# Three tiles mixed ahead of the first FFN, the mixer four tiles ahead through DRAM

**Profiler page.** One profiled execution on the slowest core, in us unless ns is written; L12 is line 12 of the kernel. 1 busy time (PEld: TensorE's weight loads), 2 busy tenths in 40 slices (PEclk: granted clock), 3 DMA queues, 4 the chain that ended last, 5 costly groups with the idle time before them and its releaser, 6 DMA issues.

```text
span 1383.8 us, 26778 instructions; the slowest of 8 cores (1374.2 to 1383.8 us)
## 1 busy us (share of the span) xinstructions
PE 1289.6 (93%) x8738; PEld 859.2 (62%) x8882; DVE 715.0 (52%) x1909; ACT 514.3 (37%) x1123; POOL 357.9 (26%) x360
## 2 busy tenths in 40 slices
PE   5893479999999999999999999999999999999996
PEld 1462246666767676766667676767676766767674
DVE  1357323646546564646474655556465646455421
ACT  0111212535344343425253534434352535353321
POOL 1010113443333323222222222232222222222231
PEclk9885668999999999999999999999999999999998
DMA  9999985899979686644445453535354443544353
GB/s 224 292 282 236 203 168 77 142 174 150 190 153 197 129 196 147 189 123 142 148 122 165 126 153 122 168 108 164 118 173 126 140 153 120 157 135 121 118 176 105
DMA packets 89755, 219.03 MB, mean 158 GB/s; under 512 B 5906, under 2 KB 6162, under 8 KB 85780
## 3 DMA queue, kind: packets, MB, share of 16 engines
q1 hardware_dynamic: 72180, 174.16, 41.2%
q0 software_dynamic: 17440, 43.16, 21.5%
HBM read 235.29 MB, written 25.17 MB: 188 GB/s over the span
## 4 chain that ended last, share of the span: by engine, by line
PE 90%; DMA 4%; DVE 3%; issue 2%; ACT 0%; SPq 0%; DVEq 0%; POOL 0%; ACTq 0%; POOLq 0%
PE ps L593 32%; PE ps L472 31%; PE ps L452 8%; PE ps L426 4%; PE ps L416 4%; PE ps L432 4%; DMA fc_sb<-wada 2%; PE ps L401 2%; PE ps L494 1%; DMA fc_sb<-wadb 1%; PE ps L488 1%; DVE fc_sb L905 1%; DMA fc2buf<-w_fc 1%; PE ps L440 1%; DVE xb L905 1%
## 5 line engine op out<-in xcount | busy, mean ns | idle before, releaser
L593 PE MATMUL ps<-hP,fc_sb 128*128 128x256 bf16 x4096 | 489.9, 275 | 4.2 <-ACT hP L618 4.2
L379 POOL TENSOR_TENSOR hid<-rl 128x512 bf16<-128x512 f32 x256 | 273.6, 1069 | 794.2 <-ACT rl L708 788.7
L472 PE MATMUL ps<-fc2buf,hid 128*128 128x512 bf16 x1936 | 468.3, 381 | 7.2 <-POOL hid L379 0.8
L593 PEld LDWEIGHTS ps<-hP,fc_sb 128*128 128x128 bf16 x4096 | 402.3, 99 | 92.3 <-issue 7.0
L472 PEld LDWEIGHTS ps<-fc2buf,hid 128*128 128x128 bf16 x2048 | 200.5, 98 | 194.0 <-issue 9.3
L708 ACT ACTIVATE rl<-ps 128x512 f32<-128x512 f32 x256 | 153.5, 600 | 389.3 <-PE ps L593 386.5
L452 PE MATMUL ps<-w_out_sb,yT 128*128 128x512 bf16 x496 | 118.3, 388 | 8.4 <-DVE tmp L860 7.4
L618 ACT ACTIVATE hP<-ps,mc 128x128 bf16<-128x128 bf16 x256 | 92.9, 467 | 60.8 <-PE ps L401 51.2
L452 PEld LDWEIGHTS ps<-w_out_sb,yT 128*128 128x128 bf16 x512 | 50.7, 99 | 70.9 <-issue 14.3
L673 ACT ACTIVATE junk<-ps 128x512 bf16<-128x512 f32 x64 | 38.2, 597 | 145.4 <-PE ps L452 145.4
L757 DVE TENSOR_SCALAR hP<-ps,mc 128x128 bf16<-128x128 bf16 x256 | 67.5, 336 | 44.1 <-PE ps L401 43.0
(11 more groups left out here) (95 smaller groups left out, 1007.5 us busy)
## 6 DMA issues: line engine op xcount, KB each, us to landing
fc2buf<-fc2s SPq DMA_DIRECT2D x200, 512.0 KB, 4.4
fc2buf<-w_fc POOLq DMA_DIRECT2D x56, 512.0 KB, 8.0
xb<-x SPq DMA_DIRECT2D x16, 1024.0 KB, 8.0
out<-xb SPq DMA_DIRECT2D x32, 512.0 KB, 6.5
fc_sb<-wada SPq DMA_DIRECT2D x12, 1024.0 KB, 38.0
fc_sb<-wadb SPq DMA_DIRECT2D x11, 1024.0 KB, 21.9
fc_sb<-w_fc POOLq DMA_DIRECT2D x4, 2048.0 KB, 24.7
fc2s<-fc2buf SPq DMA_DIRECT2D x16, 512.0 KB, 7.5
```

What stands on the lines that cost most here:

```text
L379: e.tensor_tensor(out=hid[:, jp % 3, :], in0=rl[:, jp % 2, :], in1=rl[:, jp % 2, :], op=ALU.mult).then_inc(S["g_hid"], 1)
L472: ins = e.matmul(ps[:, 2 * s + hf, :], lhsT=hid[:, jp % 3, jj * T + s * 128:jj * T + (s + 1) * 128], rhs=fc2buf[:, sl, jj, hf * 512:(hf + ...
L593: ins = e.matmul(ps[:, FB[jp % 2], jj * T:(jj + 1) * T], lhsT=fc1_sb[:, fc1_home(jp // 4), k, (j % 8) * 128:(j % 8 + 1) * 128], rhs=h2T[:, ...
```

**Timings so far.**

- time, median of 3 (us): 1386.69
- profiled execution: time / span of the slowest core (us): 1385.53 / 1383.8
- spans of the 8 cores (us): 1374.2 to 1383.8
- TensorE busy: 1289.6 us, 93%
- VectorE busy: 715.0 us, 52%
- ScalarE busy: 514.3 us, 37%
- GpSimd busy: 357.9 us, 26%
- chain that ended last: TensorE / DMA / VectorE: 90% / 4% / 3%
- HBM read / written: 235.29 / 25.17 MB

**Task.**

```python
def reference(x, c, w_ada, b_ada, ...):
    mod = jax.nn.silu(c) @ w_ada + b_ada
    shift1, scale1, gate1, shift2, scale2, gate2 = [
        m[:, None, :] for m in jnp.split(mod, N_MOD, axis=-1)]
    h = rms_norm(x, norm1_pre) * (1.0 + scale1) + shift1
    z = h @ w_in                                     # 1024 -> 1536
    y_a = spatial_gating(z[..., : 2 * D_A], ...)     # gelu, layer norm, 128x128 per chunk
    y_b = multiscale_pool(z[..., 2 * D_A:], ...)     # trailing windows 2, 4, 8, 16
    mix = jnp.concatenate([y_a, y_b], axis=-1) @ w_out
    x = x + gate1 * rms_norm(mix, norm1_post)
    h = rms_norm(x, norm2_pre) * (1.0 + scale2) + shift2
    f = jnp.square(jax.nn.relu(h @ w_fc1)) @ w_fc2   # 1024 -> 4096 -> 1024
    return x + gate2 * rms_norm(f, norm2_post)
```

**Modification.** The mixers of tiles 0, 1 and 2 stand ahead of the first FFN, with the first norm of tile 3; the third sum (gate2) moves there too. The FFN of tile 0 has the rest of tile 3's mixer and all of tile 4's between its steps. From then on the FFN of tile i carries the mixer of tile i+4, so the last four FFNs carry none. The mixer has a buffer of x of its own (x of tile 2 lies in two of the slabs); from tile 2 on its result is stored to DRAM and loaded again into one of two buffers for the FFN. Stage 6 is split into 6, 7 and 9, and the mixers ahead of the loop alternate between two pairs of PSUM banks. VectorE makes all three sums as before, over other staging places. The tile in which a slab of `w_fc2` is written back becomes a table, and of `w_fc1` the last two quarters are loaded after the third sum.

```diff
+PRE = 3
+AHEAD = 4
+
+WB = (3, 2, 4, 1, 3, 2, 4, 3, 3, 2, 4, 1, 3, 2, 4, 4)
+
+STEADY = {3: (1,), 4: (3,), 5: (4,), 6: (5,), 7: (6, 9, 7), 9: (8,), 11: (10,), 12: (11,)}
+NORM2 = {13: 13, 14: 14, 15: 15}
+
+FIRST = {0: ((3, 5),), 1: ((3, 6), (3, 9), (3, 7)), 3: ((3, 8),), 4: ((3, 10), (3, 11)), 8: ((4, 1),), 9: ((4, 3), (4, 4)),
+         10: ((4, 5), (1, 13)), 11: ((4, 6), (4, 9), (4, 7), (1, 14)), 12: ((1, 15),), 13: ((4, 8),), 14: ((4, 10), (4, 11))}
...
+def stages(i, jp, nt):
+
+    if i == 0:
+        return FIRST.get(jp, ())
+    mixed = tuple((i + AHEAD, m) for m in STEADY.get(jp, ())) if i + AHEAD < nt else ()
+    return mixed + (((i + 1, NORM2[jp]),) if jp in NORM2 and i + 1 < nt else ())
+
+
+def mixed_by(i, nt):
+
+    return min(i + AHEAD + 1, nt)
+
+
+def ffns_before(t):
+
+    return max(t - AHEAD, 0)
+
+
+def banks(t, m):
+
+    if t == 1 or (t == 3 and m == 4):
+        return FB
+    return MB
...
-        def xs(slot, s):
-            return xb[:, slot, s * 1024:(s + 1) * 1024]
+        def xs(i, s):
+
+            return xb[:, i % 2, s * 1024:(s + 1) * 1024]
+
+        def xm_tile(t):
+
+            if t < 2:
+                return xb[:, t, :]
+            if t == 2:
+                return fc2buf[:, 2:4, :, :].rearrange("p a j n -> p (a j n)").bitcast(F32)
+            return xb[:, 2, :]
...
-        PAIR_HOME = ((4, 5, 6, 7), (0, 1, 2, 3), (8, 2, 3, 2))
+        PAIR_HOME = ((4, 5, 6, 7), (0, 1, 2, 3), (1, 2, 3, 0))
...
-            e.dma_start(out=out_d[at:at + 128, :], in_=xs(i % 3, s)).then_inc(S["st_x%d" % (i % 3)], 16)
-
-        def sp_x_load(e, i):
-            if i >= 3:
-                e.wait_ge(S["st_x%d" % (i % 3)], 32 * (i // 3))
-            elif i == 2:
-                e.wait_ge(S["p_red"], 3)
-            e.dma_start(out=xb[:, i % 3, :].rearrange("p (s d) -> p s d", s=2),
-                        in_=rows2(x_d, i)).then_inc(S["l_x%d" % (i % 3)], 16)
+            e.dma_start(out=out_d[at:at + 128, :], in_=xs(i, s)).then_inc(S["st_x%d" % (i % 2)], 16)
+
+        def sp_x_load(e, t):
+
+            if t > PRE:
+
+                e.wait_ge(S["st_m%d" % ((t - 1) % 6)], 32 * spills(t - 1))
+            e.dma_start(out=xm_tile(t).rearrange("p (s d) -> p s d", s=2), in_=rows2(x_d, t)).then_inc(x_sem(t)[0], 16)
+
+        def spills(t):
+
+            return t // 6 + (1 if t % 6 >= 2 else 0)
+
+        def sp_spill(e, t, s):
+
+            if 2 <= t < NT:
+                e.wait_ge(S["d_res"], 4 * t + 2 * s + 2)
+                at = t * T + s * 128
+                e.dma_start(out=x2s_d[at:at + 128, :], in_=xm(t, s)).then_inc(S["st_m%d" % (t % 6)], 16)
+
+        def sp_x2_load(e, i):
+
+            if 2 <= i < NT:
+                e.wait_ge(S["st_m%d" % (i % 6)], 32 * spills(i))
+                e.wait_ge(S["st_x%d" % (i % 2)], 32 * (i // 2))
+                e.dma_start(out=xb[:, i % 2, :].rearrange("p (s d) -> p s d", s=2),
+                            in_=rows2(x2s_d, i)).then_inc(S["l_x%d" % (i % 2)], 16)
...
+            elif slot > 0:
+                e.wait_ge(S["d_unit"], 8 + 2 * slot + 2)
+            else:
+                e.wait_ge(S["p_red"], 2)
...
+                        sp_x2_load(e, i + 1)
+                    if i == 0:
+                        if jp == 0:
+                            sp_spill(e, 2, 0)
+                            sp_spill(e, 2, 1)
+                        if jp in (5, 6):
+                            sp_spill(e, 3, jp - 5)
+                        if jp == 7:
+                            sp_x_load(e, 4)
+                        if jp == 15:
+                            sp_spill(e, 4, 0)
+                    elif jp in (13, 14):
+                        sp_spill(e, t, jp - 13)
                 sp_slab(e, 16 * i + 18)
                 sp_slab(e, 16 * i + 19)
+                if i == 0:
+                    sp_spill(e, 4, 1)
+                if t + 1 < NT:
+                    sp_x_load(e, t + 1)
...
-            if c < 3:
-                e.wait_ge(S["p_red"], 1 if c < 2 else 2)
-            else:
-                e.wait_ge(S["d_unit"], 24)
+            e.wait_ge(S["p_red"], 1 if c < 2 else 3)
...
-            for n in range(9, 11):
-                pe_ada(e, n)
+            pe_mix(e, 0, 7)
+            pe_ada(e, 9)
+            pe_ada(e, 10)
+            pe_mix(e, 1, 4)
             e.wait_ge(S["a_wsp"], 1)
             pe_mix(e, 0, 8)
             pe_ada(e, 11)
+            pe_mix(e, 1, 5)
             e.wait_ge(S["l_wout"], 16)
             pe_mix(e, 0, 10)
             pe_mix(e, 0, 11)
+            pe_mix(e, 1, 6)
+            pe_mix(e, 2, 4)
+            pe_mix(e, 1, 7)
             pe_late(e, 0)
+            pe_late(e, 1)
+            pe_mix(e, 2, 5)
+            pe_mix(e, 1, 8)
+            pe_mix(e, 2, 6)
+            pe_mix(e, 1, 10)
+            pe_mix(e, 1, 11)
+            pe_mix(e, 2, 7)
             pe_mix(e, 0, 15)
-            pe_late(e, 1)
+            pe_late(e, 2)
+            pe_mix(e, 2, 8)
+            pe_mix(e, 3, 4)
+            pe_mix(e, 2, 10)
+            pe_mix(e, 2, 11)
...
-                    if n == 3:
-                        pe_late(e, 2)
-                    if n == 4:
-                        e.wait_ge(S["d_gp"], 6)
-                    if i + 1 < NT:
-                        pe_mix(e, i + 1, jp)
+                    for t, m in stages(i, jp, NT):
...
+            dve_mix(e, step, 0, 9)
+            dve_mix(e, step, 0, 7)
             for n in range(8, 11):
                 dve_ada(e, n)
+            dve_mix(e, step, 1, 1)
+            dve_mix(e, step, 1, 3)
+            dve_mix(e, step, 1, 4)
             dve_mix(e, step, 0, 8)
             dve_ada(e, 11)
-            dve_late(e, 0, range(8))
+            dve_mix(e, step, 1, 5)
             e.wait_ge(S["d_gp"], 4)
             dve_mix(e, step, 0, 10)
             dve_mix(e, step, 0, 11)
-            dve_late(e, 1, range(4))
+            dve_mix(e, step, 1, 9)
+            dve_late(e, 0)
+            dve_mix(e, step, 2, 1)
+            dve_mix(e, step, 2, 3)
+            dve_mix(e, step, 2, 4)
+            dve_mix(e, step, 1, 7)
+            dve_late(e, 1)
+            dve_mix(e, step, 2, 5)
+            dve_mix(e, step, 1, 8)
+            dve_mix(e, step, 1, 10)
+            dve_mix(e, step, 1, 11)
+            dve_mix(e, step, 2, 9)
+            dve_modulation(e, 1)
+            dve_mix(e, step, 2, 7)
+            dve_late(e, 2)
             dve_mix(e, step, 0, 13)
             dve_mix(e, step, 0, 14)
-            dve_late(e, 1, range(4, 8))
-            dve_modulation(e, 1)
             e.wait_ge(S["d_mc"], 4)
             dve_mix(e, step, 0, 15)
+            dve_mix(e, step, 2, 8)
+            dve_mix(e, step, 3, 1)
+            dve_mix(e, step, 3, 3)
+            dve_mix(e, step, 3, 4)
+            dve_mix(e, step, 2, 10)
+            dve_mix(e, step, 2, 11)
+            dve_gate2(e)
             for i in range(NT):
                 for jp in range(16):
-                    if i + 1 < NT and (jp > 1 or i == 0):
-                        dve_mix(e, step, i + 1, jp)
-                    if i == 0 and jp == 2:
-                        dve_late(e, 2, range(8))
-                    if i == 0 and jp == 3:
-                        e.wait_ge(S["l_g2"], 16)
-                        e.wait_ge(S["p_red"], 3)
-                        for hf in range(2):
-                            cols = slice(hf * 512, (hf + 1) * 512)
-                            e.tensor_tensor(out=gp2[:, cols], in0=ps[:, MB[hf], :], in1=gp2[:, cols],
-                                            op=ALU.mult).then_inc(S["d_gp"], 1)
-                    if jp == 14 and i + 2 < NT:
-                        dve_mix(e, step, i + 2, 1)
+                    for t, m in stages(i, jp, NT):
+                        dve_mix(e, step, t, m)
```

More of the change, by code:

```diff
@@ L291, in sync_program @@
             e.dma_start(out=Bt[:].rearrange("p h t -> p (h t)"), in_=bspb_d[:, :]).then_inc(S["l_bt"], 16)
-            e.dma_start(out=bada_row(0), in_=bada_d[:, 0:1024]).then_inc(S["l_ba0"], 16)
+            e.dma_start(out=fc2buf[0:1, 0:2, :, :].rearrange("p a j n -> p (a j n)").bitcast(F32),
+                        in_=bada_d[:, :]).then_inc(S["l_ba"], 16)
             e.dma_start(out=gp1[:], in_=n1pb_d[:, :]).then_inc(S["l_g1"], 16)
+            sp_x_load(e, 1)
             for n in range(8, NB):
                 sp_ada(e, n)
[L296 to L299, removed]
+            for j in range(4):
+                sp_late(e, 0, j)
+            sp_x_load(e, 2)
+            for j in range(4):
+                sp_late(e, 1, j)
             e.dma_start(out=gp2[:], in_=n2pb_d[:, :]).then_inc(S["l_g2"], 16)
@@ L393, in pe_transposes @@
             for s in range(2):
                 e.wait_ge(S[act_h] if s == 0 else S[dve_h], i + 1)
[L395 to L399, removed]
                 for k in range(8):
-                    ins = e.transpose(out=bank_bf(MB[s])[:, k * 128:(k + 1) * 128],
```

(134 more changed lines are left out.)

177 lines of the change are left out of this document (96 added, 81 removed).

**Forecast.** The prediction took TensorE to bound the FFN loop, and VectorE's in-order program to set its start. A start at 237 us plus 1157 us remaining gave 1394 us, range 1368 to 1414 at 8 in 10.

**Effect.** The kernel now needs 6.2% more time.

The changed kernel takes 1472.36 us (median of 4) against 1386.76 before: a ratio of 1.0621, 95% interval 1.06 to 1.0642, about 86 us slower. The profiled execution has a span of 1470.9 us against 1383.8.

The account below looks back on a forecast made before the run.

Parts of the forecast that it names:

- the extra trip through DRAM is issued well ahead and I give it nothing: The mixed x's added trip through DRAM: claimed to be issued early enough to cost no time, 0 us in the sum.
- nothing in the loop waits noticeably: In the FFN loop once it runs: claimed bound by TensorE, with no noticeable waits; no time was set for them.
- The loop's remainder, 1157 us: FFN loop from its start to the end: 1194 us before, two input stages more (3.5), 41 less; 1157 us.
- The 1194 us: Steady part of the FFN loop in the kernel before, from about 189.5 us to 1383.8 us.
- the sum added 3.5: In the FFN loop's remainder: two more input stages were claimed to add 3.5 us.
- The start, 237 us: Stretch before the FFN loop: VectorE's in-order program, from 122 us on, lets the loop start near 237 us.
- 99 us of VectorE work: Before the FFN loop, from 122 us: 68 us for two mixers, 21 for two sums, 10 for norms.
- 15 for matmuls and waits: Before the FFN loop: matmuls and waits between VectorE's pieces were claimed to take 15 us.
- The 34 us for a mixer: VectorE ahead of the first FFN: each mixer estimated at 34 us, from stage times, first norm and spatial eviction included.
- The gap for the third sum's weights: In the idle stretch before the FFN loop, the third modulation sum of the kernel before waits 15.54 us for weights.
- The way to slower that was named: Low TensorE clock, VectorE hand-over waits: start near 260 us, first tiles starve for FFN weights, 1420 us; slower: 0.18.
- The gain term, 39 us for two mixers: Two mixers' TensorE work, 39 us, leaves the FFN loop for the idle stretch before it, plus 2 us of tile 3's.

**Why the prediction was wrong.**

The forecast was 1394 us, no change beyond 2%, as a sum: the FFN loop starts at 237 us, and 1157 us remain. The kernel took 1472.36 us. The main cause that the forecast missed is in the loop, and it is a wait, not work: the mixer has one buffer for its x, so the next x can't be fetched before the mixed one is stored. With a second buffer the kernel was 37 us faster. Of the 77 us between the forecast and the span of 1470.9 us, that buffer is 43 by the slowest cores, a start later than forecast 15, and 19 lie in the loop for other reasons.

**The step that failed: "the extra trip through DRAM is issued well ahead and I give it nothing", and with it that nothing in the loop waits noticeably.** That is true of the load back for the FFN, and in the kernel with two buffers cutting the trip's data changed the time by nothing (ratio to the kernel before 1.035 and 1.0353). But the trip's store stands before the mixer's own load of x. Before the change three buffers rotated; an x was fetched at 283.56 us, took 11.9 us to land and was first read at 322.22, with 27 us to spare. After it, in the FFN of tile 0, the store took 7.83 and the load 11.58 us in series, and ScalarE, which runs in order, stood idle in front of that x for 14.97 us while TensorE ran dry behind it for 17.2; the later tiles repeat it, ever shorter, until about 720 us. In the loop ScalarE idled 41.1 us for x, in six waits. With a second buffer, and with it each x loaded about one FFN earlier, the ratio fell from 1.0621 to 1.0353, 37 us, and the loop from its first matmul to the end took 1175.8 us instead of 1218.9. The Trainium skill, Trainium Kernel Development and Optimization, Best Practices, says to double-buffer so that DMA and compute overlap; this case's trace agrees, with 43 us of loop for one buffer (40 by the median over the cores).

**The loop's remainder, 1157 us, measured 1218.9.** 43 of these 62 us are the buffer. The other 19 are in the kernel with two buffers too. Part is an error in the sum. The 1194 us were counted from 189.5 us, and by then the kernel before had done the first products of four FFN steps and the second products of two. At the loop's steady pace, 1.75 and 1.73 us a step, that is 10.5 us of matmuls which the changed kernel does after its start; the sum added 3.5. For the other 12 us TensorE's named waits are the nearest account: 13.7 us in the loop with two buffers (5.3 for the second norm of tile 1 is the longest) against 1.3 before. Neither share was tested by a run, and both loops begin at a lowered clock: 0.96 from 280 to 360 us with two buffers, 0.74 from 189.5 to 210 us and 0.89 to 245 us before. So moving two mixers out made the loop 18 us shorter than the 1194.3 us of before (1175.8), where I had counted on 37. By the medians over the eight cores it is 12 us (1188 and 1175.6), as the two slowest cores of before are some 6 us above the others.

**The start, 237 us, measured 252.0.** The mechanism was right: VectorE's in-order program set the start. With the three sums cut short, 19.6 us less of its work, the loop began at 237.4 us (by the medians over the cores 235.0 instead of 251.6) and the ratio fell to 1.0519, 14 us. The terms were wrong, in two directions. Behind tile 0's output stage, from 122 us, the forecast put 99 us of VectorE work (68 for two mixers, 21 for two sums, 10 for norms) and 15 for matmuls and waits, which add up to 236. From 123.8 to 252.0 us VectorE was busy 77.5 us, with three sums in it and not two, and idle 50.7 us. The 34 us for a mixer were elapsed time of stages, not work, and the waits between the pieces were set at less than a third; 14.6 us of them are for TensorE's spatial product alone. That the start was only 15 us off is luck: the two errors partly cancel. The gap for the third sum's weights, which had been 15.54 us, was indeed closed; what was a wait for data became a queue behind VectorE. TensorE was busy 10.40 of 40 us from 120 and 8.63 of 40 us from 200 us, so the idle time that two mixers were to fill was mostly made anew around them. Putting VectorE's pieces in another order changed the stretch from tile 0's output stage to the loop by 0.3 us (124.7 against 125.0).

**The balance.** Against the kernel before, the loop starts 62.5 us later (252.0 against 189.5), and is 18.5 us shorter once the buffer is doubled; the single buffer adds 43.1: 62.5 - 18.5 + 43.1 = 87.1, the difference of the spans, which are start and loop together. Both pieces were needed for 6%: with sums cut and buffer doubled together the ratio was 1.0231, 54 us below the changed kernel.

**The way to slower that was named** (a start near 260 us and first tiles that starve for FFN weights, 1420 us) had the start nearly right and the starving wrong: TensorE's waits in the changed kernel name no `fc2` slab at all. Its time was too low for the same reason as the forecast: the single buffer stood in no term and in no rival.

**The gain term, 39 us for two mixers,** was right as work: the groups of the mixer's matmuls cost 121.1 us for the output and 60.6 for an input stage, as before (118.3, with 496 of 512 records, and 59.9). It was wrong to count it as time: it is gained only if the start doesn't move by more, and the start moved by 62.5 us.

**What to carry to other kernels.**

When a change gives a stage its own buffer and a store behind it, follow that one buffer through a whole round (last write, store, load, first read) and compare the round with the slack before the first read; issue times of the other transfers say nothing about it. Work moved into an idle stretch gains only if the engine that hands it over has time there: add up that engine's in-order work and, as a term of its own, its waits for the others (here 77.5 and 50.7 us), and don't take the elapsed time of a stage for work. When a new loop is priced from a stretch of the old one, count what the old one had already done where the stretch begins (here 10.5 us). And compare starts over all cores, from a common point behind the first loads, before an earlier start is put down to an edit.

**What the runs showed of the hardware.**

Short gaps cost more than their length. With one buffer TensorE was busy 33.24 us of the 40 from 400 us at a mean granted clock of 0.84 (a mixture of its levels 1.2 and 2.4 GHz), with two it was busy 39.74 us at 1.00. From the first FFN matmul to the end the same 8137 matmuls kept TensorE busy 1159.8 us in the changed kernel and 1152.3 in the kernel with two buffers and VectorE's other order; of the 41.2 us between these two loops 33.7 are idle time and 7.5 the slower matmuls. TensorE of the changed kernel around the gap before x of tile 4:

```profile
301.66 1.91 PE L739 MATMUL ps<-hP,fc_sb 128*128 128x256 bf16 x16
303.41 1.89 PE L600 MATMUL ps<-fc2buf,hid 128*128 128x512 bf16 x8
322.47 1.86 PE L493 MATMUL ps<-ident_sb,hbf 128*128 128x128 bf16 x16 [17.18 <-ACT hbf L775]
324.13 3.38 PE L739 MATMUL ps<-hP,fc_sb 128*128 128x256 bf16 x16
327.35 1.89 PE L600 MATMUL ps<-fc2buf,hid 128*128 128x512 bf16 x8
```

The same 16 matmuls (L739) took 1.91 us before the gap and 3.38 behind it. The Trainium skill, TensorE: Matmul & The Clock Gate, "HAM oscillation — how this bites in real kernels", tells of a kernel in which each wait for DMA sends TensorE back to the low clock, so that the next matmuls start slow. By that rule, the trace agrees: 3.38 us against 1.91 behind the gap above, and a granted clock of 0.84 in the 40 us with a wait for x, 1.00 in the same 40 us without it.

DRAM was read and written at 199 GB/s over the changed kernel's span, and taking 29 MB out of the kernel with two buffers changed the loop by 1 us. The Trainium skill, HBM Reference, gives about 358 GB/s as the effective share of a core; over its span no run here came above 206.
